# Split query and key statistics in the first attention of a two-block fp32 kernel

**Trace summary.** How to read it: one execution, slowest core, us unless ns; L and a number is a source line. 1 busy time by engine, 2 the same in 40 slices (tenths; PEclk the granted TensorE clock), 3 DMA queues, 4 the chain that set the end, 5 groups by cost and what they waited for, 6 DMA issues and landing times.

```text
span 1894.7 us, 23852 instructions
## 1 busy us (share of the span) xinstructions
PE 1877.6 (99%) x8791; PEld 1555.2 (82%) x8791; DVE 922.6 (49%) x1494; ACT 553.2 (29%) x1109; POOL 1402.5 (74%) x1676
## 2 busy tenths in 40 slices
PE   9999999999999999999999999999999999999998
PEld 7777788888888888888888888888899888888886
DVE  5888788753442212135776773333654543122124
ACT  5666544331121101022366551111322211010012
POOL 6554479999887777778667657777898777777773
PEclk9999999999999999999999999999999999999999
DMA  5222123333333333333453323333343333333321
GB/s 172 80 76 70 48 81 95 98 111 112 99 91 100 100 93 97 100 94 97 122 135 89 89 58 99 100 98 113 101 123 101 89 100 94 95 101 100 90 83 61
DMA packets 345941, 182.67 MB, mean 96 GB/s; under 512 B 14989, under 2 KB 341811, under 8 KB 345828
## 3 DMA queue, kind: packets, MB, share of 16 engines
q1 hardware_dynamic: 343890, 177.88, 32.7%
q10 hardware_dynamic: 1938, 3.29, 0.7%
HBM read 178.99 MB, written 2.15 MB: 96 GB/s over the span
## 4 chain that ended last, share of the span: by engine, by line
PE 96%; DVE 2%; ACT 1%; issue 0%; DVEq 0%; DMA 0%; SPq 0%; ACTq 0%
PE bank L724 28%; PE bank L726 28%; PE bank L728 28%; PE bank L860 2%; PE bank L812 1%; PE bank L838 1%; PE bank L1076 1%; PE bank L1078 1%; PE bank L1077 1%; PE bank L792 1%; PE bank L1142 1%; PE bank L823 1%; PE bank L1162 1%; PE bank L906 0%; DVE aPR L1853 0%
## 5 line engine op out<-in xcount | busy, mean ns | idle before, releaser
L643 POOL TENSOR_TENSOR WL<-RAW,WH 128x256 fp32r<-128x256 f32 (+2 forms) x1276 | 1029.5, 837 | 29.5 <-POOL WH L637 0.4
L637 POOL TENSOR_SCALAR WH<-RAW 128x1024 fp32r<-128x1024 f32 (+3 forms) x331 | 356.8, 1078 | 404.0 <-PE bank L728 356.1
L724 PE MATMUL bank<-HH,WH 128*128 128x512 f32 x1560 | 618.2, 396 | 0.5 <-DVE HL L1782 0.5
L728 PE MATMUL bank<-HH,WL 128*128 128x512 f32 x1560 | 614.0, 394 | 0.0
L726 PE MATMUL bank<-HL,WH 128*128 128x512 f32 x1560 | 610.7, 391 | 0.0
L724 PEld LDWEIGHTS bank<-HH,WH 128*128 128x128 f32 x1560 | 293.3, 188 | 60.5 <-issue 5.9
L728 PEld LDWEIGHTS bank<-HH,WL 128*128 128x128 f32 x1560 | 293.1, 188 | 59.1 <-issue 1.9
L726 PEld LDWEIGHTS bank<-HL,WH 128*128 128x128 f32 x1560 | 293.4, 188 | 58.0 <-issue 3.1
L2040 DVE TENSOR_TENSOR X<-X,bank 128x512 f32<-128x512 f32 x80 | 55.0, 688 | 234.8 <-PE bank L728 234.7
L724 PE MATMUL bank<-UH,WH 128*128 128x512 f32 x256 | 99.6, 389 | 0.0
L726 PE MATMUL bank<-UL,WH 128*128 128x512 f32 x256 | 99.6, 389 | 0.0
(11 more groups left out here) (390 smaller groups left out, 2958.9 us busy)
## 6 DMA issues: line engine op xcount, KB each, us to landing
RAW<-in_w_in SPq DMA_DIRECT2D x107, 512.0 KB, 3.7
RAW<-in_w_up SPq DMA_DIRECT2D x32, 512.0 KB, 3.8
RAW<-in_w_down SPq DMA_DIRECT2D x32, 512.0 KB, 3.6
RAW<-in_w_ffn_gate SPq DMA_DIRECT2D x22, 512.0 KB, 3.7
RAW<-in_w_ffn_up SPq DMA_DIRECT2D x22, 512.0 KB, 3.6
RAW<-in_w_xkv SPq DMA_DIRECT2D x16, 512.0 KB, 3.8
RAW<-in_w_ffn_down SPq DMA_DIRECT2D x16, 512.0 KB, 3.9
RAW<-in_w_proj_attn SPq DMA_DIRECT2D x8, 512.0 KB, 3.6
```

The source lines that it names most:

```text
L637: nc.gpsimd.tensor_scalar(WH[:, s, 0:k, :], RAW[:, s, 0:k, :], 1.0, 1.0, ALU.mult, ALU.mult).then_inc(S_[f"hi_made{s}"], 1)
L643: nc.gpsimd.tensor_tensor(WL[:, s, own_tiles, :], RAW[:, s, own_tiles, :], WH[:, s, own_tiles, :].bitcast(F32), ALU.subtract).then_inc(S_[ ...
L724: mm(psum[s][:, 0:n], WH[:, s, k, :], hi(k), start=(k == 0), stop=False)
L728: last = mm(psum[s][:, 0:n], WL[:, s, k, :], hi(k), start=False, stop=(k == tiles - 1))
```

**Old kernel.**

| what | value |
|---|---|
| median of three runs | 1896.98 us |
| the profiled execution's own time | 1896.49 us |
| its span in the profile | 1894.7 us |
| PE (TensorE matmul) busy | 1877.6 us, 99% |
| POOL (GpSimd) busy | 1402.5 us, 74% |
| DVE (VectorE) busy | 922.6 us, 49% |
| ACT (ScalarE) busy | 553.2 us, 29% |
| PE's share of the chain that ended last | 96% |
| granted TensorE clock over the span | 0.998 |

**Task.**

```python
q, k, v, xr, gr, g_attn, g_rnn = jnp.split(einsum('bsd,de->bse', rmsnorm(x), w_in), offs, axis=-1)
q = rmsnorm(q.reshape(B, S, 8, 2, 64), q_g)      # mean of squares over 64 columns
k = rmsnorm(k.reshape(B, S, 8, 2, 64), k_g)
logits = einsum('bqhcd,bkhcd->bhcqk', q_blk, k) * scale + bias   # masked above the diagonal
p = softmax(logits)
attn = p[:, :, 0] - lam * p[:, :, 1]
out = rmsnorm(einsum('bhqk,bkhe->bqhe', attn, v), subln_g) * (1 - lambda_init)
```

**Change tried.** For heads 1 to 7, ACT writes the query and key squares twice, once in fp32 (SQ) and once rounded (SQH); POOL subtracts them into SQL, between the parts of its work on the unit qkv(h+1, 1) and ahead of them in qkv(h+1, 2); the statistic is two matmuls on a rounded `HALVESR`. The first statistic goes ahead of the transposes of the probabilities (after 14 of 24 steps), the second after 8 of 10 steps. Head 0's statistic stays one fp32 matmul. The output's squares reuse the buffers of side 1, and their rounded copy is a second square. The scores of heads 1 to 7 wait for part 0 alone before the first tile and for part 1 before the second. On DVE the queries are taken from the bank one combination sooner, q is normalised and the output's remainder is cut ahead of the probabilities' remainders, and the keys are cut in two places. `decay_scales` moves from unit qkv(4, 1) to qkv(5, 0).

```diff
 # POOL, in cut(), between the parts of a unit's subtraction
+                head, side = divmod(units.place[name, it, j] - 4, 3)
+                if side == 1 and 1 < head < HEADS:
+                    squares_lo(head, 1)
                 for part in range(parts):
+                    if part == 2 and side == 0 and 1 < head < HEADS:
+                        squares_lo(head, 0)
...
+            def squares_lo(h, side):
+                pool.wait_ge(S_["a_qk_sq"], 4 * h + 2 * side)
+                nc.gpsimd.tensor_tensor(M1["SQL"][:, side, :], M1["SQ"][:, side, :],
+                                        M1["SQH"][:, side, :].bitcast(F32), ALU.subtract).then_inc(S_["pool_made"], 1)
...
                 if (name, it, j) == ("qkv", 2, 1):
+                    squares_lo(1, 0)
                     pool.wait_ge(S_["a_probs"], NB)
+                    squares_lo(1, 1)
 # TensorE
-                pe.wait_ge(S_[tag + "_qk_hi"], 2 * h + 22 if kind is KIND_SWA else 6 * h + 6)
-                pe.wait_ge(S_[tag + "_qk_lo"], 2 * h + 12 if kind is KIND_SWA else 4 * h + 4)
+                parted = kind is KIND1 and h
+                pe.wait_ge(S_[tag + "_qk_hi"], 2 * h + 22 if kind is KIND_SWA else 6 * h + (4 if parted else 6))
+                pe.wait_ge(S_[tag + "_qk_lo"], 2 * h + 12 if kind is KIND_SWA else 4 * h + (3 if parted else 4))
                 for t in range(8):
+                    if t == 1 and parted:
+                        pe.wait_ge(S_["a_qk_hi"], 6 * h + 6)
+                        pe.wait_ge(S_["a_qk_lo"], 4 * h + 4)
...
-                run(steps, share[1])
+                if kind is KIND1:
+                    run(steps, share[1][0])
+                    if stats:
+                        stats(0)
+                    run(steps, share[1][1])
                 pe.wait_ge(S_[tag + "_row_max"], h * 8 + 8)
                 transpose_probs(tag, M, kind, h, 0)
                 transpose_probs(tag, M, kind, h, 1)
-                if stats:
-                    stats(0)
...
             def qk_stat1(h, n, side):
-                pe.wait_ge(S_["a_qk_sq"], 2 * h + 1 + side)
-                stat("a", n + side, halves[:], M1["SQ"][:, side, :])
+                if h == 0:
+                    ...
+                pe.wait_ge(S_["pool_made"], 2 * h + side)
+                pe.wait_ge(S_["a_stat_free"], n + side)
+                mm(STAT[:], HALVESR[:], M1["SQH"][:, side, :], start=True, stop=False)
+                mm(STAT[:], HALVESR[:], M1["SQL"][:, side, :], start=False, stop=True).then_inc(S_["a_stat"], 1)
...
-                    steps, share = chain(...), ((3,) * 5 + (4,) * 3, 24, (5, 5), 2)
+                    steps, share = chain(...), ((3,) * 5 + (4,) * 3, (14, 10), (8, 2), 2)
 # ACT
                 A(M1["SQ"][:, side, :], M1["QN"][:, side, :], ACT.Square).then_inc(S_["a_qk_sq"], 1)
+                if h:
+                    A(M1["SQH"][:, side, :], M1["QN"][:, side, :], ACT.Square).then_inc(S_["a_qk_sq"], 1)
...
+                    rsqrt_stat("a", 3 * h + 2, 1.0 / 64, M1["RQ"][:, 0, :])
                     square1(h + 1, 1)
                 for n in range(4):
                     probs_hi("a", M1, KIND1, h, n)
                     if n == 1 and not last:
-                        rsqrt_stat("a", 3 * h + 2, 1.0 / 64, M1["RQ"][:, 0, :])
+                        q_hi1(h + 1)
                         rsqrt_stat("a", 3 * h + 3, 1.0 / 64, M1["RQ"][:, 1, :])
-                        q_hi1(h + 1)
                     if n >= 2 and not last:
-                        k_hi1(h + 1, (0,) if n == 2 else (1, 2, 3))
+                        k_hi1(h + 1, (0,) if n == 2 else (2, 1, 3))
 # DVE: take_qk1(h + 1, 0) now ahead of the third combination
                 if not last:
                     take_qk1(h + 1, 1)
+                    norm_qk1(h + 1, 3 * h + 2, 0)
+                if h:
+                    out_lo1(h - 1)
                 for n in range(4):
                     probs_lo("a", M1, KIND1, h, n)
-                    if n == 1 and not last:
-                        norm_qk1(h + 1, 3 * h + 2, 0)
-                    if n == 1 and h:
-                        out_lo1(h - 1)
...
                     if n == 1 and not last:
+                        q_lo("a", M1, 6 * (h + 1) + 1)
                         norm_qk1(h + 1, 3 * h + 3, 1)
-                        q_lo("a", M1, 6 * (h + 1) + 1)
-                    if n == 3 and not last:
-                        for part in range(2):
-                            k_lo("a", M1, 6 * (h + 1) + 3, part)
+                    if n >= 2 and not last:
+                        k_lo("a", M1, 6 * (h + 1) + 1 + n, n - 2)
```

More of the change, by code:

```diff
@@ L230, in program @@
         ones = sb("ones", [P, P])
-        onesr = sb("onesr", [P, P], F32R)
+        onesr, HALVESR = sb("onesr", [P, P], F32R), sb("HALVESR", [P, P], F32R)
         halves = sb("halves", [P, P])
@@ L292, in attention_memory @@
                 m["RQ"] = sb(tag + "RQ", [P, 3, S])
-                m["SQ"] = sb(tag + "SQ", [P, 3, S])
+                m["SQ"] = sb(tag + "SQ", [P, 2, S])
             if tag == "f":
@@ L305, in attention_memory @@
                 m["OR"] = sb(tag + "OR", [P, S])
-                m["OSH"], m["OSL"] = sb(tag + "OSH", [P, S], F32R), sb(tag + "OSL", [P, S], F32R)
+                m["SQH"], m["SQL"] = sb(tag + "SQH", [P, 2, S], F32R), sb(tag + "SQL", [P, 2, S], F32R)
             return m
@@ L621, in clear_keys @@
                 nc.gpsimd.memset(zeros, 0.0).then_inc(S_["pool_made"], 1)
-                pool.wait_ge(S_["pool_made"], {"a": 1, "f": 2}[tag])
+                pool.wait_ge(S_["pool_made"], {"a": 1, "f": 2 * HEADS}[tag])
                 for part in range(2):
@@ L681, in _ @@
                     mask_decay(h, part)
-                if (name, it, j) == ("qkv", 4, 1):
+                if (name, it, j) == ("qkv", 5, 0):
                     decay_scales()
@@ L867, in attend @@
                         v_transpose(tag, M, h)
-                run(steps, share[1])
+                if kind is KIND1:
[3 more added lines that the diff above has]
+                    run(steps, share[1][1])
+                else:
+                    run(steps, share[1])
                 pe.wait_ge(S_[tag + "_row_max"], h * 8 + 8)
@@ L897, in qk_stat1 @@
             def qk_stat1(h, n, side):
-                pe.wait_ge(S_["a_qk_sq"], 2 * h + 1 + side)
-                stat("a", n + side, halves[:], M1["SQ"][:, side, :])
+                if h == 0:
+                    pe.wait_ge(S_["a_qk_sq"], 1 + side)
+                    stat("a", n + side, halves[:], M1["SQ"][:, side, :])
+                    return
+                pe.wait_ge(S_["pool_made"], 2 * h + side)
+                pe.wait_ge(S_["a_stat_free"], n + side)
+                mm(STAT[:], HALVESR[:], M1["SQH"][:, side, :], start=True, stop=False)
+                mm(STAT[:], HALVESR[:], M1["SQL"][:, side, :], start=False, stop=True).then_inc(S_["a_stat"], 1)
             pe.wait_ge(*once("ident_made"))
@@ L944, in head1 @@
                 if h == 0:
-                    steps, share = steps0, ((2,) * 8, 18, (4, 4), 3)
+                    steps, share = steps0, ((2,) * 8, (12, 6), (6, 2), 3)
                 elif last:
                     steps = chain(from_h("first", 0, 0), from_h("first", 0, 1), from_h("rnn", 0, 1))
-                    share = (2,) * 4 + (3,) * 4, 20, (5, 5), 3
+                    share = (2,) * 4 + (3,) * 4, (20, 0), (5, 5), 3
                 else:
-                    steps, share = chain(*[from_h("qkv", h + 1, j) for j in range(3)]), ((3,) * 5 + (4,) * 3, 24, (5, 5), 2)
+                    steps, share = chain(*[from_h("qkv", h + 1, j) for j in range(3)]), ((3,) * 5 + (4,) * 3, (14, 10), (8, 2), 2)
                 attend("a", M1, KIND1, h, steps, share,
@@ L958, in out_stat1 @@
                 pe.wait_ge(S_["a_stat_free"], n)
-                mm(STAT[:], onesr[:], M1["OSH"][:], start=True, stop=False)
-                mm(STAT[:], onesr[:], M1["OSL"][:], start=False, stop=True).then_inc(S_["a_stat"], 1)
+                mm(STAT[:], onesr[:], M1["SQH"][:, 1, :], start=True, stop=False)
+                mm(STAT[:], onesr[:], M1["SQL"][:, 1, :], start=False, stop=True).then_inc(S_["a_stat"], 1)
             for h in range(0, HEADS - 1):
@@ L1379, in head1 @@
                     act.wait_ge(S_["a_o_sq"], 3 * h)
-                A(M1["SQ"][:, 2, :], M1["OR"][:], ACT.Square).then_inc(S_["a_o_sq"], 1)
-                act.wait_ge(S_["a_o_sq"], 3 * h + 1)
-                A(M1["OSH"][:], M1["SQ"][:, 2, :], ACT.Copy).then_inc(S_["a_o_sq"], 1)
+                A(M1["SQ"][:, 1, :], M1["OR"][:], ACT.Square).then_inc(S_["a_o_sq"], 1)
+                A(M1["SQH"][:, 1, :], M1["OR"][:], ACT.Square).then_inc(S_["a_o_sq"], 1)
             def out_hi1(h):
@@ L1698, in _ @@
                 if t == 3:
-                    act.wait_ge(S_["pool_made"], 2 + NB * 8 + 1)
+                    act.wait_ge(S_["pool_made"], 2 * HEADS + NB * 8 + 1)
```

(24 more changed lines are left out.)

**Estimate beforehand.** The prediction took TensorE to bound the kernel: 5.6 us saved by cheaper statistics, less 2.0 us of new waits, plus 0.6 us given back, makes 4.2 us gained, so 1892.8 us, range 1889.8 to 1896.0 us.

**After the run.** New time over old: 1.0047, so close to no change.

The changed kernel takes 1905.49 us (median; 1904.91 to 1906.62), against 1896.75 us for the kernel before on the same chip: 8.7 us slower, ratio 1.0047 with a 95% interval of 1.0035 to 1.0059. The forecast was 1892.8 us, faster.

A forecast was written before the change was run, and what follows sets the result against it.

The forecast's parts named there:

- TensorE bounds this kernel here and is nearly closed: In the first attention, between 165 and 205 us, TensorE was said to be busy 39.90 of 40.00 us.
- a statistic costs 0.86 us as one fp32 matmul and 0.46 us as a pair: Two statistics in each of heads 1 to 7, fourteen in all, each 0.40 us cheaper on TensorE: 5.6 us saved.
- the key's halves come 3.4 to 3.9 us after the keys are taken from their bank: Key bank taken at 103.12 us, halves ready about 106.5 to 107.0, second statistic up at about 106.2: waits of tenths.
- all new waits cost 2.0 us: TensorE's waits for the added second squares and POOL subtractions ahead of the statistics, put at 2.0 us in total.
- taking the queries earlier and letting the scores wait for one part at a time give back 0.6 us: In the attention heads, less TensorE waiting from these two moves: about 0.6 us gained, as little waiting was left.
- The strongest rival of the forecast: POOL's subtraction 0.8 us late in each of seven heads, TensorE waits 5.6 us, time 1897 us; no separate chance given.

**Why the prediction was wrong.**

The main cause of the slowdown is that TensorE waits for POOL's subtractions of the squares. With the subtractions still made at their places but not waited for, the kernel took 1896.6 us, 8.9 us less than the changed kernel's 1905.5. The rest of the account, each difference taken against the kernel before that was measured beside the run:

| step | us | how it was had |
|---|---|---|
| cheaper statistics and the rest of the new order, without POOL and with the old key cuts | -4.4 | 1892.8 against 1897.2 |
| keys cut in two places, with the new order of ACT's copies | +1.6 | that kernel against the one without subtractions, 1894.1 |
| POOL's work for the subtractions, not waited for | +2.5 | 1894.1 against 1896.6 |
| the wait for the subtractions | +9.0 | 1896.6 against 1905.5 |
| sum | +8.7 | 1905.5 against 1896.8 |

The two middle steps are no larger than the intervals of the two runs that each comes from, and rest on the trace as well: a steady head took 24.81 us in the fastest of these runs, then 25.20, 25.38 and 26.47 us. The last step is three times as large as its uncertainty. In the three runs without the wait the second matmul of a pair read the rounded squares again, so that it needed no subtraction and the statistic left the remainder out.

Point by point:

- Forecast: TensorE bounds the kernel here and is nearly closed. Right: a steady head took 25.34 us before and 26.47 us after, and the change left TensorE less to do.
- Forecast: a statistic costs 0.86 us as one fp32 matmul and 0.46 us as a pair, which saves 5.6 us in all. Right in size. The pair takes 0.47 us where it does not wait (157.26 to 157.73 us in the run without subtractions), and with POOL's link gone and the old key cuts the kernel is 4.4 us faster, so most of the 5.6 us is there to be had.
- Forecast: the key's halves come 3.4 to 3.9 us after the keys are taken from their bank, the statistic 3.1 us after it, so some heads wait a few tenths. Right: the halves came after 3.5 us and the second statistic stood 0.43 us late in a steady head.
- Forecast: all new waits cost 2.0 us. This is the step that failed, and the way it failed is that only the key's way was followed. The second statistics, which the sum had in view, stood 3.0 us late in all; the first statistics, for which nothing was summed, stood 6.6 us late. The first statistic was moved up, from behind the transposes of the probabilities to 17 product matmuls after the end of the query's product. The trace after shows its way: POOL first rounds the next weight unit (1.05 us) and subtracts two quarters of it (1.56 us), all after the query's product has freed the slot, and only then subtracts the squares (1.59 us), although both squares had been there since 157.88 us. The halves come at 159.87 us, and the matmul that TensorE would have begun at about 159.16 begins at 159.93. That is 0.77 us late in each steady head. POOL's queue is about half of it: the subtraction began 0.41 us after the squares were there, and begun at once it would by its own 1.59 us still have ended at about 159.47 us, 0.3 us too late (an estimate). In the first of the seven heads, where the wait was 2.04 us, POOL began 0.08 us after the squares, so there the place alone was too early. With the two statistics moved four and two product matmuls later (six and two in the first head), and nothing else changed, the kernel took 1897.9 us: most of the waiting was a matter of place.
- Forecast: taking the queries earlier and letting the scores wait for one part at a time give back 0.6 us. Wrong in sign, as far as the runs tell: the fastest run, with the cheaper statistics and the old key cuts, is 4.4 us under the kernel before instead of 5.6, and the new key cuts cost 1.6 us more, so by these figures the new order cost about 2.8 us (an estimate; no run took the earlier queries out alone). In a steady head of the changed kernel the value transposes stood 0.61 us late (under 0.1 before) and the last value matmuls 0.36 us (before, an earlier value matmul stood 0.27 us late and the last ones none). The second wait is shown to come from cutting the keys in two places: DVE's first key remainder now stands ahead of the last remainder of the probabilities and itself waits for ACT's rounding, so the value matmuls wait for the keys of the next head. With the old cuts this wait was gone and the kernel 2.9 us nearer to the one before. The wait of the transposes did not go with it.
- The strongest rival of the forecast was that POOL's subtraction arrives 0.8 us late in every one of seven heads, which gives 1897 us and no gain. The mechanism was the right one; it had one statistic of two and no loss behind it, where the statistics stood 9.6 us late and the kernel took 1905.5 us.

Why the wait at the first statistic is not made up later: a steady head falls into two stretches. From its value transposes to the take of the next keys out of their bank it takes 13.95 us before and 15.11 us after, and this holds its whole loss: the first statistic now stands here, with its 0.77 us of wait. From the take of the keys to the next value transposes the kernel before needs 11.38 us and the changed one 11.37 us, though the second has one statistic less in that stretch and a cheaper other one. In the changed kernel the chain of waits there has no TensorE work on it; it is DVE's queue, with ACT's in between, so the 0.43 us of the second statistic stand beside it. With the subtractions made and no statistic waiting for them, the stretch still took 11.10 us. In the fastest run, with neither POOL's subtractions nor the keys cut in two places, this stretch still takes 10.60 us and the transposes still wait 0.65 us. That DVE's queue there bounds the head, and would have to be shortened before the whole 5.6 us can come, is read from the traces; no run tested it.

POOL's work also costs where nobody waits for it, 2.5 us by the medians. In the traces 2.1 us of it lie between the value transposes of the first head and those of the third: 47.97 us with the subtractions left out, 50.03 us with them made and not waited for. A steady head is only 0.18 us longer. In the first head DVE's sum of the two weighted probabilities took 1.66 us with POOL's subtraction beside it and 0.75 us with the subtraction left out (timelines of DVE, first without and then with the subtraction). That this is what costs the 2.1 us is not shown.

```profile
50.90 0.75 DVE L1888 SCALAR_TENSOR_TENSOR aPR<-aPR,RS 128x512 f32<-128x512 f32 x1
```

```profile
51.96 1.66 DVE L1896 SCALAR_TENSOR_TENSOR aPR<-aPR,RS 128x512 f32<-128x512 f32 x1
```

DVE's subtraction of two SBUF operands for the query remainders shows the same slowing. It had a median of 687 ns before and 1119 ns in the changed kernel, where POOL's weight cut runs beside it. The two lines of that operation, first the kernel before, then the changed one (duration min/median/max in ns, first and last start):

```profile
L1836 DVE TENSOR_TENSOR aQS<-aQN,aQS x16: 684/687/1117, 35.2 to 212.4; 64x512 fp32r<-64x512 f32 x16
```

```profile
L1868 DVE TENSOR_TENSOR aQS<-aQN,aQS x16: 686/1119/1292, 35.7 to 219.6; 64x512 fp32r<-64x512 f32 x16
```

The squares are not the only reason for it: with POOL's subtractions left out, six of the 16 still took 1117 to 1121 ns beside the weight cut, and with the subtractions made and not waited for, the median was 778 ns. So this operation does not account for the 2.5 us between these two runs.

The Trainium skill states in "GPSIMD Engine Reference", section Specifications, that POOL's SBUF interfaces are shared with VectorE and that the contention meets VectorE's instructions with two SBUF inputs. The traces agree in part: this operation has two such inputs, took 684 to 692 ns in every run where POOL did nothing beside it, and about 1.6 times as long in more than half of the cases where POOL's weight subtraction ran; but six of the 16 took 684 to 751 ns with that subtraction beside them throughout, in the run without the squares' subtraction.

**What to carry to other kernels.**

When work is taken from a bound engine and its input is made by a slower one, follow each new link from the event that frees its first step, through everything that stands ahead of it in the slow engine's queue, and set that against the bound engine's own steps up to the consumer; do it for every copy of the link, not for the one that looks tight. Where a link is late, first try the place of its consumer: here two statistics moved later by four and two matmuls (six and two in the first head) gave back 7.6 of 8.7 us. An operation moved up in an in-order queue puts its own wait ahead of all that stands behind it, so "sooner" for the keys meant 0.36 us later for the last values of each head.

**What the runs showed of the hardware.**

POOL's subtraction of 128x512 squares took 1295 to 1591 ns, median 1503; DVE's subtraction of the same shape on the same tiles, for the output's squares, had a median of 765 ns in the same trace. The Trainium skill gives 1.96 times for such an operation in "GPSIMD Engine Reference", section Elementwise — side-by-side cycle accounting, at a size of 2048. The two medians here stand at the same ratio, but DVE's single times run from 683 to 1397 ns and no run here separates either engine's time alone.

An fp32 matmul of 512 columns held TensorE 0.86 us and a pair on rounded operands 0.46 us, with the granted clock at 1.00, its higher level of 2.4 GHz, in both stretches, so the fp32 one costs what nearly four rounded ones do (0.23 us each).
